# A hybrid attention and RWKV-7 layer on eight cores: the conditioning product moves to TensorE, the scan is re-timed and its state passing rewritten

## The diff under test

1. All eight `w_ada` tiles go to PE, with `silu(c)` spread to 32 columns (`CB`) as the stationary operand: four matmuls per tile, each 512 wide and each on its own 32 columns of the array. ACT takes the sums (`MODS`), PE turns them by four transposes, DVE adds the biases. The ring holds 6 tiles; weight slot 0 is loaded between tiles 3 and 4, the constants behind tile 5.
2. DVE normalises all eight `X` tiles. `h` is made by DVE (even tiles) and ACT (odd tiles), and all eight low halves by DVE; POOL has no part in either.
3. `DG` is gone. Right sides and tokens are turned by plain transposes, and the decays go on small operands instead: `GAP` (decay between the middles of neighbouring chunks) scales the map when ACT takes it and the state when DVE takes it, `SNAP` scales the states that the own chunk reads.
4. The state is kept per head as 64x64 blocks on 64 columns: `state_map` is one matmul per head, the rest of what it computed is summed in PSUM by `pass_on` (six matmuls of 64 columns a chunk), DVE does one instruction a chunk, and the choice of the state becomes a sum over seven states in `apply_state` (16 matmuls for 2). A third buffer holds tokens and own products.
5. Pairs 2 and 3 begin two ticks earlier (20 and 30), every step one tick earlier, and the blocks are turned at the end of a pair's third step. The last tick is 45 instead of 47.

```diff
-        ADA = 5
+        in_left = 6
+        WA = [LEFT[:, k % in_left * 2 * D:(k % in_left + 1) * 2 * D] for k in range(KD)]
...
-                    if k >= ADA and k - ADA in ROWS_BY_PE:
-                        sp.wait_ge(p_ada, ROWS_BY_PE.index(k - ADA) + 1)
-                    elif k >= ADA:
-                        sp.wait_ge(d_acc, 2 * ROWS_BY_DVE.index(k - ADA) + 2)
-                    sp.dma_start(WA[k % ADA], w_ada[k * P:(k + 1) * P, 0:2 * D]).then_inc(s_ada[k % ADA], 16)
-                for n in range(WRING):
+                    if k >= in_left:
+                        sp.wait_ge(p_ada, k - in_left + 1)
+                    sp.dma_start(WA[k], w_ada[k * P:(k + 1) * P, 0:2 * D]).then_inc(s_ada[k], 16)
+                    if k == 3:
+                        sp.dma_start(WR[:, 0], w_slots[0]).then_inc(s_w[0], 16)
+                    if k == 5:
+                        sp.dma_start(CST[:, :], consts[:, 0:KEPT]).then_inc(s_ident, 16)
...
-                for k in NORMED_BY_POOL:
-                    pool.wait_ge(s_x[k], 16)
-                    pool.tensor_tensor(X[:, k], X[:, k], RSTD[:, :], ALU.mult).then_inc(g_xn, 1)
...
-                    pool.wait_ge(a_hh, k + 1)
-                    pool.tensor_tensor(HL[:, k], X[:, k], HH[:, k].bitcast(F32), ALU.subtract).then_inc(g_hl, 1)
...
+                def modulate(k):
+                    act.wait_ge(d_xn, k + 1)
+                    act.activation(X[:, k], X[:, k], ACT.Identity, scale=AM[:, k:k + 1], bias=BM[:, k:k + 1]).then_inc(a_h, 1)
+
+                def h_high(k):
                     act.wait_ge(d_h, k + 1)
                     act.activation(HH[:, k], X[:, k], ACT.Copy).then_inc(a_hh, 1)
+                high(0)
+                act.wait_ge(p_ada, KD)
+                act.activation(MODS, PS[:, 6, :], ACT.Copy).then_inc(a_mods, 1)
+                act.wait_ge(d_mod, 2)
+                modulate(1)
+                for k in range(0, KD, 2):
+                    h_high(k)
+                    if k + 3 < KD:
+                        modulate(k + 3)
+                    h_high(k + 1)
...
-                            dve.scalar_tensor_tensor(out=a, in0=wt, scalar=CACT[:, k:k + 1], in1=a, op0=ALU.mult, op1=ALU.add).then_inc(d_acc, 1)
...
+                for k in range(KD):
+                    dve.wait_ge(s_x[k], 16)
                     dve.tensor_tensor(X[:, k], X[:, k], RSTD[:, :], ALU.mult).then_inc(d_xn, 1)
...
+                    edges(k)
                     if k + 1 < KD:
                         modulate(k + 1)
-                    if k % 2 == 0:
-                        dve.wait_ge(a_hh, k + 1)
-                        dve.tensor_tensor(HL[:, k], X[:, k], HH[:, k].bitcast(F32), ALU.subtract).then_inc(d_hl, 1)
+                    h_low(k - 1)
+                    if k + 1 < KD:
+                        edges(k + 1)
+                    h_low(k)
...
-                for n, k in enumerate(ROWS_BY_PE):
-                    pe.wait_ge(s_ada[k % ADA], 16 * (k // ADA + 1))
-                    for j in range(2 * KD):
-                        at = 2 * KD * (n + 1) + j
-                        m = pe.matmul(PS[:, 6, at:at + 1], WA[k % ADA][:, j * P:(j + 1) * P], CACT[:, k:k + 1], start=True, stop=True)
...
+                groups = [slice(32 * j, 32 * j + 32) for j in range(4)]
+                pe.wait_ge(d_cb, 1)
+                for k in range(KD):
+                    pe.wait_ge(s_ada[k], 16)
+                    for j, rows in enumerate(groups):
+                        m = pe.matmul(PS[rows, 6, :], CB[:, k], WA[k][:, j * HALF:(j + 1) * HALF], start=(k == 0), stop=(k == KD - 1))
                     m.then_inc(p_ada, 1)
-                pe.wait_ge(d_acc, 2 * len(ROWS_BY_DVE))
-                for j in range(2 * KD):
-                    m = pe.matmul(PS[:, 6, j:j + 1], ACC[:, j * P:(j + 1) * P], ONES[:, 0:1], start=True, stop=True)
+                pe.wait_ge(a_mods, 1)
+                pe.wait_ge(s_ident, 16)
+                for j in range(4):
+                    m = pe.transpose(PS[:, 7, j * P:(j + 1) * P], MODS[:, j * P:(j + 1) * P], cst("ident"))
...
-        dve.tensor_tensor(m["DG"][:, :].rearrange("p (c n) -> p c n", c=STEP), g["cst"]("ident").unsqueeze(1).broadcast_to((P, STEP, P)),
-                          emu.unsqueeze(2).broadcast_to((P, STEP, P)), ALU.mult).then_inc(self.d_dg, 1)
-        dve.tensor_tensor(em2, emu, emu, ALU.mult).then_inc(self.d_em, 1)
+        lo, hi, emu = max(pos, 1), min(pos + STEP, OTHERS), m["EMU"]
+        gap = m["GAP"][:, p, lo:hi]
...
-            pe.matmul(kappa, m["KA"][:, u, at], m["DG"][:, at], start=True, stop=True)
+            pe.transpose(kappa, m["KA"][:, u, at], g["cst"]("ident"))
...
-                    last = pe.matmul(g["PS"][:, c // 2, (2 * (c % 2) + n) * P:(2 * (c % 2) + n + 1) * P], keyed[:, u, at], m["DG"][:, at], start=True, stop=True)
+                    last = pe.transpose(g["PS"][:, c // 2, (2 * (c % 2) + n) * P:(2 * (c % 2) + n + 1) * P], keyed[:, u, at], g["cst"]("ident"))
...
-BEGIN = [t0 + 2 * j for t0 in (0, 10, 22, 32) for j in range(NDUO)]
-STEPS_AT = {7: 6, 9: 7, 13: 8, 17: 9, 19: 10, 23: 11}
-FIRST_STEP, FIRST_RATES_AT = 6, 5
-SUBSTITUTE_AT = {1: (0, 9), 2: (14, 21), 3: (24, 31)}
+BEGIN = [t0 + 2 * j for t0 in (0, 10, 20, 30) for j in range(NDUO)]
+STEPS_AT = {6: 6, 8: 7, 12: 8, 16: 9, 18: 10, 22: 11}
+FIRST_STEP, FIRST_RATES_AT = 6, 4
...
+                        if stage == 5 and not own(d):
+                            e = maps(d)
+                            act.wait_ge(p_tb[u], sum(not own(x) for x in range(u, d + 1, RING)))
+                            if e >= 4:
+                                act.wait_ge(p_ch, chain_count(e - 4))
+                            if d // NDUO * NSTEP >= FIRST_STEP:
+                                R.gaps_ready(act, d // NDUO, chunks_of(d)[-1])
+                            for c, pos in enumerate(chunks_of(d)):
+                                scale = GAP[:, d // NDUO, pos:pos + 1] if pos else 1.0
+                                act.activation(TB[:, e % 4, c], PS[:, bank(d), c * HD:(c + 1) * HD], ACT.Copy, scale=scale).then_inc(a_tb, 1)
+                            act.wait_ge(a_tb, chain_count(e))
+                            act.sem_inc(done[u], 1)
...
-                            for z in range(2):
-                                for h in range(2):
-                                    r = halves(h)
-                                    last = dve.scalar_tensor_tensor(out=RE[r, z], in0=m["RR"][r, p % 3, z], scalar=EMU[r, p, OTHERS + z:OTHERS + z + 1],
-                                                                    in1=PS[r, bank(d), (2 * z + h) * P:(2 * z + h + 1) * P], op0=ALU.mult, op1=ALU.add)
+                            for h in range(2):
+                                r = halves(h)
+                                mapped_r = PS[r, bank(d), :].rearrange("p (z h n) -> p z h n", z=2, h=2)[:, :, h, :]
+                                last = dve.tensor_tensor(RE[r], m["RR"][r, p % 3], mapped_r, ALU.add)
...
-                            dve.tensor_copy(S[:, :], B).then_inc(d_s, 1)
+                            dve.tensor_copy(S[:, 0], mapped).then_inc(d_s, 1)
+                        else:
+                            dve.wait_ge(d_s, n)
+                            dve.scalar_tensor_tensor(out=S[:, pos], in0=S[:, pos - 1], scalar=GAP[:, p, pos:pos + 1], in1=mapped,
+                                                     op0=ALU.mult, op1=ALU.add).then_inc(d_s, 1)
+                        if pos == OTHERS - 1:
                             dve.wait_ge(d_s, n + 1)
-                            dve.tensor_scalar(SF[:, :], S[:, :], g["prm"]("snap", 0), None, ALU.mult).then_inc(d_sf, 1)
-                        else:
-                            dve.scalar_tensor_tensor(out=ST[:, :], in0=S[:, :], scalar=EM2[:, p, pos:pos + 1], in1=B, op0=ALU.mult, op1=ALU.add).then_inc(d_st, 1)
-                            dve.wait_ge(d_st, n - p)
-                            dve.wait_ge(p_ch, n - p)
-                            dve.scalar_tensor_tensor(out=S[:, :], in0=PS[:, 7, 0:P], scalar=g["prm"]("keep", pos), in1=ST[:, :], op0=ALU.mult, op1=ALU.add).then_inc(d_s, 1)
-                            dve.wait_ge(d_s, n + 1)
-                            dve.wait_ge(d_sf, n)
-                            dve.scalar_tensor_tensor(out=SF[:, :], in0=S[:, :], scalar=g["prm"]("snap", pos), in1=SF[:, :], op0=ALU.mult, op1=ALU.add).then_inc(d_sf, 1)
-                        if pos == OTHERS - 1:
-                            dve.tensor_scalar(SBK[:, :], S[:, :], g["prm"]("back"), None, ALU.mult).then_inc(d_sb, 1)
+                            dve.tensor_tensor(SN[:, 0:OTHERS], S[:, :], SNAP[:, p, 0:OTHERS].unsqueeze(2).broadcast_to((P, OTHERS, HD)), ALU.mult)
+                            dve.tensor_scalar(SN[:, OTHERS], S[:, pos], SNAP[:, p, OTHERS:OTHERS + 1], None, ALU.mult).then_inc(d_sn, 1)
...
+                    for p in range(1, PAIRS):
```

(23 more changed lines are left out.)

199 lines of the change are left out of this document (94 added, 105 removed).

## The computation

```python
mod = silu(c) @ w_ada + b_ada; shift, scale, gate = split(mod, 3)
h = rms_norm(x, g_pre) * (1 + scale) + shift
q, k, v, g_att, rwkv_in, g_rwkv = split(h @ w_in)
y_att = axial_gqa_attention(q, k, v)            # 8 query heads, 2 key heads
r, kr, vr, wd, ad = split(centered_shift(rwkv_in, taps))
# both directions, 8 heads of 64: w is a decay, a a rate, kk a unit key
S = S * w - (S @ kk) a*kk + v k^T ; y = S @ r    # one step per token
out = concat(y_att * silu(g_att), group_norm(y_rwkv) * silu(g_rwkv)) @ w_out
x = x + gate * rms_norm(out, g_post)
```

## Baseline

| | before |
|---|---|
| median of 3 runs | 649.66 us (648.72 to 651.85) |
| the profiled execution | 649.83 us |
| its span on the slowest core (core 6) | 648.1 us |
| PE / PEld busy | 516.1 / 432.7 us |
| DVE / ACT / POOL busy | 409.3 / 199.7 / 246.7 us |

### One profiled run, no edit

The page is one execution under the profiler, slowest core; times in us unless marked ns, Lnnn a source line. Parts: engine busy times, 40 slices in busy tenths (PEclk is TensorE's granted clock), DMA queues, the critical chain, the costliest instruction groups (busy, mean ns, idle before and its releaser), DMA issues. The chain is left out here.

```text
span 648.1 us, 10119 instructions; the slowest of 8 cores (641.8 to 648.1 us)
## 1 busy us (share of the span) xinstructions
PE 516.1 (80%) x4058; PEld 432.7 (67%) x4058; DVE 409.3 (63%) x682; ACT 199.7 (31%) x419; POOL 246.7 (38%) x304
## 2 busy tenths in 40 slices
PE   4942679999999989689877868879897599159975
PEld 2642669999999978456545657768786488148832
DVE  0498753548476238577577654997879955065746
ACT  3400255333333224356314412344324232002120
POOL 0095365446544010000289338820089518810000
PEclk9855699999999999899678958898999789669979
DMA  8994111352352375210000020000000000005360
GB/s 232 332 315 135 33 47 52 85 185 97 108 169 66 123 231 189 73 50 25 1 0 1 1 74 2 26 26 25 1 3 1 0 2 3 0 1 163 100 129 33
DMA packets 15119, 50.83 MB, mean 78 GB/s; under 512 B 1504, under 2 KB 4960, under 8 KB 14048
## 3 DMA queue, kind: packets, MB, share of 16 engines
q1 hardware_dynamic: 15072, 50.18, 25.6%
HBM read 44.41 MB, written 5.77 MB: 77 GB/s over the span
## 5 line engine op out<-in xcount | busy, mean ns | idle before, releaser
L659 PE MATMUL PS<-HH,SPLIT 128*128 128x390 f32 x528 | 105.6, 330 | 10.6 <-DVE HL L545 8.3
L659 PEld LDWEIGHTS PS<-HH,SPLIT 128*128 128x128 f32 x528 | 87.3, 192 | 14.4 <-issue 9.2
L1038 POOL TENSOR_TENSOR XS<-XS,TMP 128x31 f32<-128x31 f32 (+15 forms) x124 | 73.2, 591 | 9.7
L1036 POOL TENSOR_TENSOR TMP<-NT,XS 128x31 f32<-128x31 f32 (+15 forms) x124 | 69.6, 561 | 9.7
L659 PE MATMUL PS<-HL,SPLIT 128*128 128x390 f32 (+1 forms) x264 | 57.5, 326 | 0.0
L1031 POOL MEMSET XS<- 128x1024 f32 x4 | 3.8, 952 | 138.3 <-DVE NT L1014 118.3
L1374 DVE TENSOR_TENSOR PLACE<-PS,RH 128x512 f32<-128x512 f32 (+1 forms) x60 | 37.2, 635 | 28.5 <-PE PS L1458 27.1
L553 DVE SCALAR_TENSOR_TENSOR X<-PS,PRM,X 128x128 f32<-128x128 f32 x72 | 19.4, 343 | 53.1 <-ACT X L355 53.1
L1458 PE MATMUL PS<-PLACE 128*128 128x128 f32 x288 | 44.9, 301 | 6.0 <-DVE PLACE L1374 6.0
L1467 PE MATMUL PS<-PLACE,INV 32*32 32x128 f32 x576 | 21.6, 288 | 31.2 <-DVE PLACE L1374 31.0
L1458 PEld LDWEIGHTS PS<-PLACE 128*128 128x128 f32 x288 | 38.5, 206 | 11.6 <-DVE PLACE L1374 8.1
(11 more groups left out here) (240 smaller groups left out, 1146.8 us busy)
## 6 DMA issues: line engine op xcount, KB each, us to landing
WR<-in_w_slots SPq DMA_DIRECT2D x27, 512.0 KB, 5.3
LEFT<-in_w_ada SPq DMA_DIRECT2D x8, 1024.0 KB, 17.8
keys<-X SPq DMA_DIRECT2D x8, 576.0 KB, 4.6
KR<-keys SPq DMA_DIRECT2D x12, 384.0 KB, 3.9
X<-in_xt SPq DMA_DIRECT2D x8, 520.0 KB, 10.7
RSTD<-in_w_ada SPq DMA_DIRECT2D x4, 512.0 KB, 4.3
LEFT<-in_w_ada SPq DMA_DIRECT2D x4, 512.0 KB, 4.6
CS<-in_consts SPq DMA_DIRECT2D x2, 512.0 KB, 11.9
```

Source lines behind the costliest of these rows:

```text
L659: m = pe.matmul(PS[:, slot_banks(n) + b, 0:hi - lo], w[:, n % 2, k, :], h[:, k, lo:hi], start=(k == 0 and term == 0), stop=(k == KD - 1 an ...
L1036: link(pool.tensor_tensor(t, NT[:, j + 1:32, j].unsqueeze(2).broadcast_to((P, low, left)), XS[:, j, 0:left].unsqueeze(1).broadcast_to((P, ...
L1038: step = pool.tensor_tensor(XS[:, j + 1:32, 0:left], XS[:, j + 1:32, 0:left], t, ALU.add)
```

## On the chip

The kernel now needs 4.7% less time.

The changed kernel takes 621.3 us (the median of 618.2, 620.45, 622.15 and 643.69) against 650.75 for the kernel before on the same chip; the ratio is 0.953, interval 0.947 to 0.959. In the run of 643.69 us the cores of one die showed a granted clock of 0.80 to 0.83 where the other die showed 0.89 to 0.91, and such runs are left out of every ratio and of the times of the experiments. The forecast was 610 with a range of 599 to 625. The gain is some 29 us and not 40: one part of the scan became slower where it should have become faster.

The account below looks back on a forecast made before the run. Bounds: a DVE chain at the start, PE in the projections, POOL's substitutions plus DVE and PE work in the scan. 649.8 - 21.7 (start) - 4.5 (preparation) - 13.7 (scan) = 609.9, called 610 us; range 599 to 625.

Parts of the forecast that it names:

- the main case: Whole kernel: about 610 us, its own range 603 to 617, chance 0.62.
- The start: Until weight slot 1 starts: w_ada sums on PE and h without POOL bring it from 93.0 to 71.3 us, -21.7.
- The preparation: Preparation in the attention block: transposes replace two-record token products and DG goes, five steps at 0.9 us, -4.5.
- (a): Scan's start to the turn of pair 2's blocks, 85 us: one tick less and DVE and PE savings, -7.7.
- (b): POOL's substitution of pair 2, 43.2 us: faster as DVE reads SBUF less beside it, -1, bounds 0 and -4.
- (c): Pair 2's inverses to pair 3's turn, 15.2 us: RE moves behind the turn and the passings shrink, -3.
- (e): Scan after pair 3's inverses: 16 ticks for 17, with small gains and losses in state and RE work, -2.
- (d): POOL's substitution of pair 3, 38.3 us: unchanged.
- The rival on latency: Scan's passings: 12 narrow records cannot overlap, each takes 0.27 us, 3.2 us a passing; +75, 685 us, chance 0.03.
- The rival of ticks on paper only: Scan: POOL's spans stay, DVE savings return as idling before the inverses; scan keeps -6, 618 us; shares the first rival's chance.
- The first rival: PE and the transfers keep what DVE gives up, column groups run one after another; gain 25, 625 us, chance 0.18.
- The second: DVE was the bound: scan gives 22, preparation 7, start 22; 599 us, chance 0.15.

Follow-up runs that it names:

- Experiment one: The kernel before with only the first block (the start) of the changed kernel, everything behind it as it was; 629.21 us, ratio 0.968.
- experiment seven: Experiment one with tokens and kappa turned by plain transposes, the diagonals' decays left out; 621.75 us, ratio 0.9528.
- experiment two: The changed kernel with the order in ticks of the kernel before; 617.5 and 617.6 us, run again 614.03 us, ratio 0.9454.
- experiment eight: Experiment one with the last pair's two state-applying matmuls issued five times each; 628.3 us, ratio 0.9674.

## Looking back

### Why the prediction was right and where it failed

The time lies in the range of 599 to 625 but outside the 603 to 617 that the main case gave itself. By the prediction's own signs a scan of more than 231 us was one of being wrong: it is 232.4 to 236.6 us on the eight cores. It gave 3.5 us in the medians, less than the lower bound of 6. That the time is still in the range owes something to luck: the last block gave 2.3 us that were not forecast.

**The start** was right in size. TensorE, the transposes and VectorE's first sum on core 1:

```profile
25.01 1.07 PE L638 MATMUL PS<-LEFT 128*32 128x512 f32 x8 [0.63 <-DMA LEFT<-in_w_ada]
...
47.38 1.94 PE L638 MATMUL PS<-LEFT 128*32 128x512 f32 x8 [1.77 <-DMA LEFT<-in_w_ada]
49.38 0.60 ACT L343 ACTIVATE HO<-PS 128x512 f32<-128x512 f32 x1 [15.55 <-PE PS L638]
50.03 1.11 PE L643 MATMUL PS<-CST,HO 128*128 128x128 f32 x4 [0.72 <-ACT HO L343]
51.18 0.17 DVE L517 TENSOR_TENSOR AM<-PS,PRM 128x8 f32<-128x8 f32 x1 [8.31 <-PE PS L643]
...
67.10 2.38 POOL L279 TENSOR_TENSOR SPLIT<-WR,SPLIT 128x1024 fp32r<-128x1024 f32 x1 [29.93 <-ACT SPLIT L332]
```

A tile takes 1.07 or 1.94 us (0.86 and 1.7 were estimated), so the four column groups do run at once; the last comes at 47.4 (48.1), the sums at 51.2, just under the 51.5 to 53 named, slot 1 at 69.5 behind GpSimd's subtraction (70 to 73 were named, so it is a little early). Experiment one gives the worth, 20.8 us.

**The preparation** was right in sum, -5.0 for -4.5, and low in its transposes' term: alone they gave 6.9. The forecast's 0.9 us a step for nine products was too little: over the six steps the three groups of experiment seven lost 9.6 us of busy time, 1.6 a step, with overlap counted twice. The 6.9 and the 5.0 hardly differ in what was reached, 111.7 and 112.3 us: 1.3 of the 1.9 lie in what they are counted from, 118.6 in experiment one and 117.3 in the kernel before. By the Trainium skill (TensorE: Matmul & The Clock Gate, Part 4: PE-mode transpose) a transpose does not count as busy time for the clock as a matmul does. No loss in clock appears in this case: over the preparation TensorE's mean clock was 0.82 to 0.90 on the eight cores of experiment seven and 0.80 to 0.85 on those of experiment one; in the changed kernel it was 0.81 to 0.90.

**(a)** was 5.8 for 7.7. The former ticks with the new operations give 4.4 of it; the tick left out gives 1.4, or 2.6 on the four cores at 79.9 us, about the 2.7 of the forecast. The other cores take 82.2 to 85.1 us; on core 1 it is the clock that takes it. The second part of (a), from pair 1's turn to pair 2's start, on cores 1 and 4 of one and the same run:

```profile
410.16:440.27 30.11, 22.86 (x269) 19.18 (x269) 18.27 (x31) 7.35 (x20) 0.00 (x1) 0.80 0.04 12
```

```profile
403.30:430.12 26.82, 20.84 (x277) 17.35 (x269) 18.21 (x31) 7.33 (x20) 0.00 (x0) 0.95 0.04 14
```

The same work, 3.3 us apart, clock 0.80 and 0.95. TensorE's groups behind its last wait ahead of this stretch and its first wait in it, core 1 and core 4:

```profile
409.51 0.64 PE L1473 MATMUL PS<-PLACE,INV 32*32 32x128 f32 x16 [2.98 <-DVE PLACE L1394]
413.93 1.93 PE L1451 MATMUL PS<-SA,INV 32*32 32x128 f32 x32 [2.57 <-DVE INV L1056]
```

```profile
402.65 1.07 PE L1473 MATMUL PS<-PLACE,INV 32*32 32x128 f32 x16 [2.97 <-DVE PLACE L1394]
407.06 1.08 PE L1451 MATMUL PS<-SA,INV 32*32 32x128 f32 x32 [1.33 <-DVE INV L1056]
```

Behind the first wait, equally long on both, core 1 is at the upper level (16 records in 0.64 us) and core 4 at the lower (1.07). Behind the second it is the other way round: core 1 takes 1.93 us for what takes core 4 1.08, and stays at the lower level until 421 us. The forecast took one core's pace for all.

**(b)** was 43.6 for the 42.3 forecast. GpSimd is hardly faster (42.8 to 43.2 us from start to end on the eight cores, 43.2 before), and VectorE, which waited 5 us for it in my picture, did not wait at all on seven cores and 0.3 us on the eighth.

**(c) is the step that failed,** +3.1 for -3. The prediction moved `RE` out of it, let the passings there shrink, and took the ticks between the two turns for the ones of before. With the former ticks the operations saved 0.9 us there (18.9 to 18.0), not 3; the new ticks added 4.0 (3.2 in the runs side by side). What it left out is that a tick taken out in front of (c) packs its work into (c): 258 records for 200, behind a wait that leaves TensorE at its lower clock. Summed over the scan, the operations alone (experiment two) gave 7.0 us, where the forecast's terms without its two ticks come to 8.3. The ticks, at -2.7 each in (a) and (e) in the forecast, came to +3.5: -1.4 in (a), +0.9 in (b), +4.0 in (c) and nothing in (e). In the profiled executions side by side they came to +0.6, in neither pair to a gain.

Against the forecast the parts of the median core miss 6.0 us: (c) 6.1, (a) 1.9, (b) 1.3 and (e) 1.1 are the losses; the start, the projections, the preparation and (d) give 2.1 back and the last block 2.3. The other 4.4 of the 10.4 missing (29.4 of 39.8, by the own times of the profiled executions) are spread: 1.9 because the medians of the parts are not those of one core, 2.5 because the slowest core lies further behind the median one.

**(d)** was right: 38.3 us, and VectorE waited 17.6 for it (20 were named). **(e)** gave 0.9 for 2. It also shrank when the transposes were set apart (46.6), as its head is such a turn. Behind the transposes it is 44.8 us in the median where 43 to 44 were named.

**The last block** changed by -2.3 where I assumed nothing, by the clock at which it starts (experiment eight).

**The rival on latency** fell: a passing of 12 narrow records takes 0.65 us at the upper clock (493.84 to 494.49), not 3.2:

```profile
493.84 0.34 PE L1506 MATMUL PS<-PLACE,TOK 128*64 128x64 f32 x4
494.01 0.29 PE L1508 MATMUL PS<-LEFT,TOK 128*64 128x64 f32 x4
494.22 0.33 PE L1512 MATMUL PS<-S,PLACE 64*64 64x64 f32 x4
494.49 0.94 PE L905 MATMUL PS<-KAL 64*128 64x128 f32 x12
```

The rival of ticks on paper only named the right symptom (no gain from them) with the wrong cause; GpSimd's spans stayed, but what decided was the work put behind the turn.

**The first rival**, that TensorE keeps what VectorE gives up, fell in the start, where the four column groups run at once. In the scan it comes nearer than the main case: VectorE's adds wait 51.1 us for TensorE where they waited 27.1, and 3.5 us were gained for its 6. **The second**, that VectorE was the bound and the scan would give 22, fell.

In shares of 650 us the ratios give: start -20.8, transposes -9.9, the state chain and maps -4.8, the new ticks +4.7. The third is the difference of two ratios, each uncertain by 2 to 3 us, measured in different groups of runs, so only its sign is fairly sure; and the second comes from a kernel that leaves the decays out.

### What to carry to other kernels

A tick removed from a hand-written order is no saving by itself; count the instructions in the stretch that follows, up to the next point where the slow engine is started, and put work where that engine is awaited anyway. Before a transfer between engines that two consumers need at different times, split it and serve the first alone. With eight cores the slowest decides, and an engine that falls to a lower clock behind some of its waits, not the same ones on every core, makes the cores differ; judge an order by the slowest core and the spread, not by one good core.

### What the runs showed of the hardware

Two cores of one run of one program spent 30.1 and 26.8 us on the same stretch, at a granted TensorE clock of 0.80 and 0.95. Behind waits of 2.98 and 2.97 us at the same place one of them was at the upper level and the other at the lower. Ten small matmuls in place of two, 1.7 us more of work just ahead of a block boundary, made the block behind it 2.8 us shorter. Four column groups of 32 columns with 512 moving columns each ran at once: 8 records in 1.07 us at the upper clock and 1.94 at the lower. Turning 46 diagonal products of the preparation into transposes cost TensorE nothing in clock.
